# Conformer mixer of a two-layer hybrid step: layer norm's sums moved to VectorE, and the third weight tiles of both pointwise products split ahead

### What is the reference?

```python
def layernorm(x, g, b):
    xf = x.astype(F32)
    mu = jnp.mean(xf, axis=-1, keepdims=True)
    xc = xf - mu
    y = xc * lax.rsqrt(jnp.mean(xc * xc, axis=-1, keepdims=True) + EPS)
    return (y * g.astype(F32) + b.astype(F32)).astype(x.dtype)
...
def causal_dwconv(buf, x, w):
    full = jnp.concatenate([buf.astype(x.dtype), x], axis=1)
    y = lax.conv_general_dilated(full, w[:, None, :].astype(x.dtype), window_strides=(1,), padding='VALID',
                                 dimension_numbers=('NWC', 'WIO', 'NWC'), feature_group_count=x.shape[-1])
    return y, full[:, -(w.shape[0] - 1):]
...
def odd_mixer(h, o, buf0, P):
    u = h @ P['w_pw1'][o] + P['b_pw1'][o]
    glu = u[..., :D_CONV] * jax.nn.sigmoid(u[..., D_CONV:])
    y, new_buf = causal_dwconv(buf0, glu, P['w_dw'][o])
    y = jax.nn.silu(layernorm(y + P['b_dw'][o], P['ln_g'][o], P['ln_b'][o]))
    return y @ P['w_pw2'][o], new_buf
...
def trunk(x, mem_k, mem_v, gdn_s, gdn_buf, cfm_buf, fox_past, P):
    ...
    for l in range(DEPTH):
        h = rmsnorm(x, P['norm_mix'][l])
        if l % 2 == 0:
            ...
            out, s_new, gb, fk, fv, flf = even_mixer(h, e, gdn_s[e], gdn_buf[e], past, P)
        else:
            o = l // 2
            out, cb = odd_mixer(h, o, cfm_buf[o], P)
        x = x + out
        x = x + cross_attn(rmsnorm(x, P['norm_x'][l]), mem_k[l], mem_v[l], l, P)
        x = x + mlp(rmsnorm(x, P['norm_f'][l]), l, P)
```

### What was edited?

Norm 4's factors are spread into PSUM in whole tiles and copied to SBUF by ScalarE, where VectorE read them from PSUM. The first two tiles of `pw1` are accumulated together, chunk by chunk, in both bank sets. The third tile of `pw1` and that of `pw2` are split by GpSimd ahead of their turn into SBUF rooms that are unused at that time. The convolution waits only for the first bank set before its first three halves, and its filler products are gone. The column sums of layer norm are added up by VectorE, so that each half needs one product by ones for its mean; the first half's squares are added by VectorE too, and the second half keeps five products for them. The second mean moves behind the first chunk of `pw2`, and the second half's variance and its spread move ahead of that product's later chunks.

```diff
+        def split_third(pool, t, hi, lo):
+
+            one = ones[:, :].rearrange("p (a n) -> p a n", a=1).to_broadcast([P, KC, P])
+            pool.wait_ge(w_loaded[t % 2], 16 * (NPAIRS + t // 2 + 1))
+            S["pool"].link(nc.gpsimd.tensor_tensor(hi, w_raw[:, t % 2], one, ALU.mult))
+            nc.gpsimd.tensor_tensor(lo, w_raw[:, t % 2], hi.bitcast(F32), ALU.subtract).then_inc(w_split, 1)
...
-        FROM_PSUM = (4, 10)
+        FROM_PSUM = (10,)
...
-            pe_spread_thirds(pe, n)
+            (pe_spread_thirds(pe, n) if n in FROM_PSUM else pe_spread(pe, n, width))
...
+            if n not in FROM_PSUM:
+                act_spread(act, n, width)
...
-        def product3_tile(pe, j, hi, lo, wait_src=None, chunks=range(KC), done={}):
-
+        def product3_tile(pe, j, hi, lo, wait_src=None, chunks=range(KC), done={}, third=None):
+
+            wh, wl = third or (w_hi[:, j % 2], w_lo[:, j % 2])
...
-                for n_pass, (wt, src) in enumerate(((w_hi, hi), (w_hi, lo), (w_lo, hi))):
+                for n_pass, (wt, src) in enumerate(((wh, hi), (wh, lo), (wl, hi))):
                     for n in range(3):
-                        ins = nc.tensor.matmul(ps[:, 3 * (j % 2) + n, 0:N3], wt[:, j % 2, k, :],
+                        ins = nc.tensor.matmul(ps[:, 3 * (j % 2) + n, 0:N3], wt[:, k, :],
...
-                product3_tile(pe, j, hi, lo, wait_src if j == 2 * l else None, CAT if name == "out" else range(KC))
+                product3_tile(pe, j, hi, lo, wait_src if j == 2 * l else None, CAT if name == "out" else range(KC),
+                              third=third_pw2 if name == "pw2" and j == 2 else None)
...
+        w3_a, w3_b = at("w3_a", XW + 12480, [P, 2, KC, P], F32R), at("w3_b", XW + 11200, [P, KC, P], F32R)
+        w3_c = at("w3_c", XW + 15448, [P, KC, P], F32R)
+        third_pw1, third_pw2 = (w3_a[:, 0], w3_a[:, 1]), (w3_b[:, :, :], w3_c[:, :, :])
+        d_sq_b = [d_sq[:, n, :] for n in range(3)] + [part(la, 15296 + 520 * n, 520) for n in range(2)]
...
+            split_third(pool, TILE0["pw2"] + 2, *third_pw2)
+            pool.wait_ge(cm["moved"], 16)
...
-            with S["pool"].loop(4, 4) as i:
+
+            def gate(i, h):
...
+            split_tile(pool, 1, 0, t0)
+            gate(0, 0)
+            for s in range(2):
+                split_tile(pool, s, 1, t0)
+            gate(0, 1)
+            with S["pool"].loop(3, 4) as i:
                 for h in range(2):
                     for s in range(2):
-                        split_tile(pool, s, i * 2 + h, t0)
-                    pool.wait_ge(psum_free, i * 4 + (GROUP0["pw1"] + 2 * h + 2))
...
             t0, g0 = TILE0["pw1"], GROUP0["pw1"]
-            pe_product3(pe, "pw1", 3, h_hi, h_lo, by_chunk(nm_out, OUT0[4]))
+            pe.wait_ge(w_split, t0 + 4)
+            pe.wait_ge(psum_free, g0)
+            for k in range(KC):
+                pe.wait_ge(nm_out, OUT0[4] + k + 1)
+                for j in range(2):
+                    for n_pass, (wt, src) in enumerate(((w_hi, h_hi), (w_hi, h_lo), (w_lo, h_hi))):
+                        for n in range(3):
+                            ins = nc.tensor.matmul(ps[:, 3 * j + n, 0:N3], wt[:, j, k, :], src[:, k, n * N3:(n + 1) * N3],
+                                                   start=(k == 0 and n_pass == 0), stop=(k == KC - 1 and n_pass == 2))
+                    if k == KC - 1:
+                        ins.then_inc(psum_ready, 1)
+            for j in range(2, 4):
+                pe.wait_ge(w_split, t0 + j + 3)
+                pe.wait_ge(psum_free, g0 + j - 1)
+                product3_tile(pe, j, h_hi, h_lo, third=third_pw1 if j == 2 else None)
+            with pe.Fori(0, 2) as i:
+                for j in range(4):
+                    pe.wait_ge(w_split, i * 4 + (t0 + j + 7))
+                    pe.wait_ge(psum_free, i * 4 + (g0 + j + 3))
+                    product3_tile(pe, j, h_hi, h_lo)
             for j in range(12, 16):
...
-            pe.wait_ge(*freed("pw1", 4))
+            pe.wait_ge(psum_free, GROUP0["pw1"] + 15)
             pe.wait_ge(cm["diag"], 4)
-            keep_busy(pe, 2)
             for n in range(7):
+                if n == 3:
+                    pe.wait_ge(*freed("pw1", 4))
                 chunk_half(n)
             pe_mean(pe, 0)
             chunk_half(7)
-            for c in range(5):
-                pe_square_sum(pe, 0, c)
             chunk_half(8, pe_var_sums)
             pe_var_spread(pe, 0)
             for n in range(9, 12):
                 chunk_half(n)
-            pe_mean(pe, 1)
...
-        MEAN, SQUARES, FACTOR = (5, 1), (7, 4), (7, 6)
+        MEAN, SQUARES, FACTOR = (5, 1), 4, (7, 6)
 
         def pe_mean(pe, h):
 
-            srcs = [glu_y[:, c, half_cols(h)] for c in range(2, 7)] + [d_sum[:, half_cols(h)], glu_y[:, 7, half_cols(h)]]
-            if h:
-                pe.wait_ge(cm["pv"], 10)
-            for i, src in enumerate(srcs):
-                if i == 5:
-                    pe.wait_ge(cm["out"], 2)
-                else:
-                    pe.wait_ge(cm["pv"], 6 * h + (6 if i == 6 else i + 1))
-                for to, off, n in bank_parts(h, MEAN[h]):
-                    ins = nc.tensor.matmul(to, ones[:], src[:, off:off + n], start=(i == 0), stop=(i == 6))
+            pe.wait_ge(cm["out"], h + 1)
+            for to, off, n in bank_parts(h, MEAN[h]):
+                ins = nc.tensor.matmul(to, ones[:], d_sum[:, 512 * h + off:512 * h + off + n], start=True, stop=True)
             ins.then_inc(cm["by_pe"], 1)
 
...
             for k in range(KC):
                 last = chunk(0, k)
-                if k in (1, 2, 3, 4):
-                    for c in {1: (0,), 2: (1,), 3: (2, 3), 4: (4,)}[k]:
-                        pe_square_sum(pe, 1, c)
-                elif k == 6:
+                if k == 0:
+                    pe_mean(pe, 1)
+                elif k == 2:
+                    for c in range(5):
+                        pe_square_sum(pe, c)
+                elif k == 3:
                     pe_var_sums(pe, 1)
+                elif k == 4:
+                    pe_var_spread(pe, 1)
             last[-1].then_inc(cm["used"], 1)
-            pe_var_spread(pe, 1)
             for k in range(KC):
                 last = chunk(1, k)
             for ins in last:
@@ -2435,11 +2477,13 @@
 
...
-                if c >= 3:
-                    act.wait_ge(cm["summed"], 5 * h + c - 2)
+                if h == 0 and c >= 3:
+                    act.wait_ge(cm["summed"], c - 2)
+                elif h == 1 and c >= 5:
+                    act.wait_ge(cm["summed"], 6 + c - 4)
+                to = d_sq_b[c % 5] if h else d_sq[:, (c - 1) % 2 if c else 2, :]
                 cols_ = half_cols(h)
-                nc.scalar.activation(d_sq[:, c % 3, 0:cols_.stop - cols_.start], glu_y[:, c, cols_], ACT.Square)\
-                    .then_inc(nm_sq, 1)
+                nc.scalar.activation(to[:, 0:cols_.stop - cols_.start], glu_y[:, c, cols_], ACT.Square).then_inc(nm_sq, 1)
...
-            for c in range(3):
+            for c in range(5):
                 square(0, c)
             out(7)
-            for c in range(3, KC):
+            for c in range(5, KC):
...
+            def add_up(h, chunks):
+                for c in chunks:
+                    dve.wait_ge(cm["pv"], 6 * h + c - 1)
+                    ins = vv.tensor_tensor(d_sum[:, half_cols(h)], d_sum[:, half_cols(h)], glu_y[:, c, half_cols(h)], ALU.add)
+                    ins.then_inc(cm["out"], 1) if c == 7 else link(ins)
+
+            def centre_first():
+                acc = d_sq[:, 2, 0:512]
+
+                def add(c):
+                    dve.wait_ge(nm_sq, 40 + c + 1)
+                    dve.wait_ge(cm["summed"], c - 1)
+                    return vv.tensor_tensor(acc, acc, d_sq[:, (c - 1) % 2, 0:512], ALU.add)
+
+                dve.wait_ge(cm["by_pe"], 1)
                 for c in range(KC):
-                    y = as_banks(h, glu_y[:, c, half_cols(h)])
-                    vv.scalar_tensor_tensor(out=y, in0=in_banks(h, MEAN[h]), scalar=-1.0 / D, in1=y,
-                                            op0=ALU.mult, op1=ALU.add).then_inc(cm["xc"], 1)
-
-            def add_squares(h):
-                wide = 512 + 8 * h
-                acc = d_sq[:, 2, 0:wide]
-                dve.wait_ge(nm_sq, 40 + 8 * h + 7)
-                link(vv.tensor_tensor(acc, acc, d_sq[:, 0, 0:wide], ALU.add))
-                dve.wait_ge(nm_sq, 40 + 8 * h + 8)
-                link(vv.tensor_tensor(acc, acc, d_sq[:, 1, 0:wide], ALU.add))
-                dve.wait_ge(cm["summed"], 5 * h + 5)
-                vv.scalar_tensor_tensor(out=as_banks(h, acc), in0=in_banks(h, SQUARES[h]), scalar=1.0 / P,
-                                        in1=as_banks(h, acc), op0=ALU.mult, op1=ALU.add).then_inc(nm_add, 8)
+                    centre_chunk(0, c)
+                    if c >= 2:
+                        add(c - 1).then_inc(cm["summed"], 1)
```

(83 more changed lines are left out.)

### What did one profiled run look like?

The page is one execution under the profiler, slowest core; times in us unless marked ns, Lnnn a source line. Parts: engine busy times, 40 slices in busy tenths (PEclk is TensorE's granted clock), DMA queues, the critical chain, the costliest instruction groups (busy, mean ns, idle before and its releaser), DMA issues.

```text
span 3802.9 us, 55303 instructions
## 1 busy us (share of the span) xinstructions
PE 3635.4 (96%) x22751; PEld 3314.5 (87%) x22751; DVE 1441.3 (38%) x1522; ACT 718.0 (19%) x1063; POOL 1202.8 (32%) x662
## 2 busy tenths in 40 slices
PE   8978899899999989999999999999998999999997
PEld 7666667688898969999999989849996999999997
DVE  3055498634352154212121336925216431212132
ACT  2044322222211131201010111133113120101010
POOL 2011011323132304444444436603130444444442
PEclk9999999999899999999999999999999999999998
DMA  2000155644325241111111111441424111111111
GB/s 92 33 12 29 59 180 171 123 123 122 127 72 187 74 172 56 45 50 45 44 50 44 45 40 58 119 103 45 167 77 166 61 45 46 48 45 50 45 45 61
DMA packets 89902, 301.96 MB, mean 79 GB/s; under 512 B 11225, under 2 KB 12458, under 8 KB 83090
## 3 DMA queue, kind: packets, MB, share of 16 engines
q1 hardware_dynamic: 72498, 203.54, 17.2%
q0 software_dynamic: 17248, 96.12, 7.2%
HBM read 272.63 MB, written 28.03 MB: 79 GB/s over the span
## 4 chain that ended last, share of the span: by engine, by line
PE 87%; DVE 7%; ACT 3%; issue 2%; DMA 1%; POOL 0%; SPq 0%; DVEq 0%; POOLq 0%; ACTq 0%
PE ps L643 57%; PE ps L613 6%; PE ps L2311 2%; PE ps L628 2%; PE ps L716 2%; PE ps L1898 1%; PE ps L1893 1%; PE ps L1518 1%; PE ps L875 1%; PE ps L894 1%; PE ps L1509 1%; PE ps L1520 1%; PE ps L1474 1%; PE ps L885 1%; DVE xT L2120 1%
## 5 line engine op out<-in xcount | busy, mean ns | idle before, releaser
L307 POOL TENSOR_TENSOR w_hi<-w_raw,ones 128x1024 fp32r<-128x1024 f32 x192 | 466.3, 2429 | 1272.7 <-PE ps L643 1154.0
L643 PE MATMUL ps<-h_hi,w_hi 128*128 128x344 f32 x3024 | 645.7, 322 | 13.8 <-POOL w_lo L308 7.2
L643 PE MATMUL ps<-h_lo,w_hi 128*128 128x344 f32 x3024 | 644.1, 321 | 0.0
L643 PE MATMUL ps<-h_hi,w_lo 128*128 128x344 f32 x3024 | 640.6, 320 | 0.0
L643 PEld LDWEIGHTS ps<-h_hi,w_hi 128*128 128x128 f32 x3024 | 510.3, 189 | 17.0 <-issue 11.2
L643 PEld LDWEIGHTS ps<-h_lo,w_hi 128*128 128x128 f32 x3024 | 513.9, 190 | 0.0
L643 PEld LDWEIGHTS ps<-h_hi,w_lo 128*128 128x128 f32 x3024 | 506.2, 189 | 0.0
L308 POOL TENSOR_TENSOR w_lo<-w_raw,w_hi 128x1024 fp32r<-128x1024 f32 x192 | 499.2, 2600 | 15.1
L643 PE MATMUL ps<-a_hi,w_hi 128*128 128x344 f32 x1536 | 326.2, 321 | 0.0
L643 PE MATMUL ps<-a_lo,w_hi 128*128 128x344 f32 x1536 | 326.0, 320 | 0.0
L643 PE MATMUL ps<-a_hi,w_lo 128*128 128x344 f32 x1536 | 324.4, 320 | 0.0
(11 more groups left out here) (487 smaller groups left out, 4289.7 us busy)
## 6 DMA issues: line engine op xcount, KB each, us to landing
w_raw<-wallb SPq DMA_DIRECT2D x224, 512.0 KB, 3.2
xT<-vpool SPq DMA_DIRECT2D x128, 256.0 KB, 2.9
xT<-kpool SPq DMA_DIRECT2D x64, 256.0 KB, 3.3
xT<-kpool POOLq DMA_DIRECT2D x64, 256.0 KB, 3.8
xT<-cmk POOLq DMA_DIRECT2D x16, 1024.0 KB, 5.2
la<-cmv POOLq DMA_DIRECT2D x14, 1024.0 KB, 7.3
w<-wall SPq DMA_DIRECT2D x13, 1024.0 KB, 6.1
x<-x_spill SPq DMA_DIRECT2D x48, 270.0 KB, 13.1
```

The lines of the kernel that those rows point to most:

```text
L307: S["pool"].link(nc.gpsimd.tensor_tensor(w_hi[:, s], w_raw[:, s], one, ALU.mult))
L643: ins = nc.tensor.matmul(ps[:, 3 * (j % 2) + n, 0:N3], wt[:, j % 2, k, :], src[:, k, n * N3:(n + 1) * N3], start=(k == chunks[0] and n_pas ...
```

### What were the times without the change?

| | before |
|---|---|
| median of 3 runs, us | 3796.33 (3794.59 to 3796.76) |
| the profiled execution's own time, us | 3804.46 |
| its span, us | 3802.9 |
| TensorE (PE) busy | 3635.4 us, 96% |
| VectorE (DVE) busy | 1441.3 us, 38% |
| ScalarE (ACT) busy | 718.0 us, 19% |
| GpSimd (POOL) busy | 1202.8 us, 32% |
| share of the chain of waits | PE 87%, DVE 7%, ACT 3%, issue 2%, DMA 1% |

### What happened to the run time?

Change in run time: -0.59%.

| | before | after |
|---|---|---|
| median, us | 3796.55 (8 runs, 3793.81 to 3801.05) | 3774.89 (8 runs, 3762.72 to 3786.24) |
| ratio to before | | 0.9941, 95% interval 0.9922 to 0.9960 |
| the profiled execution's own time, us | 3804.46 | 3768.45 |

What follows compares the result with a forecast made beforehand. The stage was taken as bound by TensorE, running almost without a gap. Terms 3.9 + 1.3 + 9.8 + 5.4 + 3.0 + 1.5 + 3.3 - 1.6 gave 26.6 us less: 3769.5 us, 8 in 10 between 3764 and 3778.

Steps and rivals of the forecast that it cites:

- First product: First pointwise product: with two tiles per chunk, its first tile's waits for VectorE, about 0.78 us at five chunks, go: 3.9 us.
- The norm's trade: Norm ahead of the first pointwise product: a split spread of the factors traded for a ScalarE copy, counted as nothing.
- Head of the convolution: ScalarE's 1.13 us and the filler's 1.34 us leave; late loads of shifted rows give half back: 1.3 us.
- Sums: Convolution's column: first mean and square sums moved to VectorE, 9.8 us, plus the whole 6.3 us of the second mean.
- Second product: `pw2`, first two tiles: waits ended and faster second half, less the new second mean's 0.9 us and two 0.8 us losses: 5.3 us.
- VectorE's pace: Second pointwise product's second half: paced by VectorE before, it then runs at TensorE's pace, an estimated 1.5 us.
- The early split: Second product: third tile's 4.25 us wait shrinks to about 1 us, 3.3 us; GpSimd slows VectorE's subtractions, about 0.8 us.
- The forecast's way to a slower kernel: Second product: hand-overs between ScalarE, VectorE and TensorE stall it, clock falls for roughly 30 us; about 3800 us, slower 0.02.

### Why the kernel is faster, and why the forecast was 5 us too large

**Main cause.** TensorE ran the convolution stage without a gap, and the column sums were part of its work. With VectorE adding up the chunks, the first mean fell from 14 matmuls in 6.21 us to 2 in 1.06, the second from 28 in 6.34 us to 4 in 1.15 (now behind the first chunk of the second product), and ten matmuls of square sums, 4.49 us, went. VectorE had stood idle for 36.7 us on end in this stage. The convolution up to the second product's first matmul went from 101.9 to 88.0 us, and the whole stretch of the change from 346.8 to 323.4. With the first product's part alone, sums as before, the kernel took 3789.8 us against 3795.2, a difference that its interval does not clear, and its convolution 101.9 us. With the sums, the moved variance and the convolution's head added to that, and only the second product's early split missing, it took 3770.0 us, and its convolution 88.0 us. That is where the gain lies. No run put the sums alone back; that this stage owes its 13.9 us to them follows from its rows, since the changes at the convolution's head lie ahead of it and the moved variance behind it.

**What was missed, at one clock.** 3.5 of the 23.4 us are TensorE's clock in the profiled run before: 2.2 us in norm 4, 1.25 us in the second product's second half. That leaves 19.9 us of work and waits, 6.7 less than the 26.6 of the forecast: 1.3 us each in the first product and at the convolution's head, 2.2 in the sums, 1.9 in the second product. The median fell by 21.7 us; the eight runs after scatter by 24 us with the clock, so the 1.8 us between is luck as far as is known. Either figure puts the time inside the forecast's range, 3764 to 3778 us: the mechanism was right, and four terms were each too large.

**First product: said 3.9 us, gave 2.6.** Pairing the first two tiles did end the five waits of 0.78 us, and each was worth more than its length, 1.04 us by the starts of the matmuls about it; at the full clock the old order had a sixth of 0.72 us. Three costs were left out. Both tiles of the pair end close together, so ScalarE's eviction, with a table load of 1.28 us ahead of it, now holds up the third tile for 1.36 us; before, it was hidden behind the second tile. The norm's trade, counted as nothing, was not even: with the norm reading PSUM at TensorE's full clock it took 12.9 us, with ScalarE's copy 14.3. The 15.6 us of the profiled run before came from a spread at the lower clock, 4.86 us for 2.62. And the time between the product's end and the convolution grew by 0.7 us, to 3.4. Counted by starts, waits of 6.2 us ended and one of 1.6 us came; less the norm's 1.4 and these 0.7 that is 2.5 us, close to the 2.6 measured.

**Head of the convolution: said 1.3 us, gave nothing.** The forecast let the wait for ScalarE's eviction and the filler products, which only keep TensorE busy, leave the time between the last product and the convolution, and estimated that the loads of the shifted rows give back half. They give back all. With the old first product that time was 2.7 us with the eviction and the fillers and 2.7 us without them; with the new one it was 3.1 us, of which 0.38 us was a wait behind the fillers, and 3.4 us. The load ends it in each of the last three: its spill lands late (7.5 us for the spill, 6.1 for the load in the chain of waits). Why it comes later behind the new first product's end is not shown.

**Sums: said 16.1 us with the first half's squares, gave 13.9.** The price of the matmuls was right. The missed term is an order on VectorE: the reciprocal of the first half was put behind three adds for the second half, and the third waits for ScalarE's eviction of a chunk that TensorE has just ended, so TensorE waited 1.83 us for its spread. With the reciprocal moved ahead of the adds the wait was gone, and the stage came to 86.1 us once 2.6 us of a stretch at the lower clock are taken off.

**Second product: said 5.3 us, gave 4.7, of which 1.25 is the clock.** The wait ahead of the second half went because the variance and its spread were moved: with them alone put back the wait was there again, 4.25 us, and the two tiles took 39.1 us for 34.1. The 1.5 us from "VectorE's pace" was a misreading. Before, this half ran partly at TensorE's lower clock (0.64 us a pair for 0.40), which is where 1.25 us of the measured gain came from; the kernel that kept the old order and ran it at the full clock shows no such term (12.0 us for the half there, 12.3 after without its two waits). The early split was priced at 3.3 us less 0.8. Without it the two tiles took 1.3 us more than after, since two of VectorE's subtractions were blocked for 1.4 us each while GpSimd split, and the waits of 0.28 and 1.09 us behind them take back part. The third tile without it also lost 2 us at the lower clock, which the times do not resolve (3770.0 us for 3774.9).

**The rivals.** The forecast's way to a slower kernel, hand-overs that stall TensorE until its clock falls for the product's 30 us, did not come about: the waits inside the second product were 0.3 to 1.1 us, and the granted clock there was 1.00. The other rival is that the gain is clock and not work. The stretches answer it: the convolution took 87.97 us in three runs that had the sums on VectorE and no stretch at the lower clock, and 101.91 us in both without them. But of the 36 us between the two profiled runs only the 19.9 us are shown to be the change, and a median of eight runs carries a few us of the clock either way.

### To carry to other kernels

Where one engine has no gap, a reduction that it does with many accumulating products is worth moving to an idle one, and the gain can be read from the rows almost to the microsecond: 16.1 us had been forecast, and with the reciprocal in its place 15.8 came. The losses come from order: for each value that the busy engine will wait for, list what stands ahead of it on the engine that makes it, and put it ahead of anything that waits for someone else. Before pricing a wait or a slow stretch, check at which clock it ran, and compare stretches of the trace rather than totals when the runs scatter by more than the term in question.

### What did the runs show of the hardware?

Waits cost more than their length. In all four runs with a wait of 4.2 to 4.3 us on TensorE ahead of the second product's second half or third tile, the matmuls behind it ran at the lower level for some 3 to 6 us (in groups of three 1.06 us for 0.64), so that 1.5 to 2.7 us were lost again. Behind the 3.3 to 3.5 us wait for the convolution's load this happened in one of four, behind the 3.0 us wait ahead of the second half in one of two, and behind the 1.8 us wait for the first half's spread in one of four, so here the wait's length alone did not decide it. The Trainium skill, "TensorE: Matmul & The Clock Gate", in the section "What's actually happening", says that the throttled state is the default and that activity releases it; these rows agree in so far as the lower level came behind waits and ended while TensorE worked on. At the full clock too a wait cost more than it shows: 1.04 us for 0.77, by the starts of the matmuls about it.

Two of VectorE's subtractions with two operands in SBUF ended 0.56 us after a GpSimd instruction that had begun earlier, 2.1 us each for 0.69, while its scaling with one operand in PSUM took 0.76 us in either case. The Trainium skill, "SBUF — State Buffer", in the section "SBUF: two separate sides", describes an exclusive lock that the first comer keeps for its whole instruction, against VectorE operations with two SBUF inputs. The trace agrees, and shows that such an overlap costs the rest of GpSimd's instruction and not a share of the speed.
